# Norms of the second feed-forward, tiles 1 to 4, moved into its first group

## What was changed

The norm of tile 1 leaves the chunks of tile 3: its sums stand ahead of the first group and its scaling goes behind the first three units of tile 0. Sums and root of tiles 2, 3 and 4 stand behind the third unit of tiles 0, 1 and 2; two of their eight scalings follow the fourth unit of that tile, six the first two units of the next. So the scaling of tile 2 no longer stands ahead of the short tile's adds. The squares stay where they were. The sums of tiles 1 to 4 use bank 7, those of tile 0 a bank of the heads' three.

```diff
-        if key[1] == 1 and ti < 3:
+        if key[1] == 1 and ti == 0:
             return turn3(key[0], "nmm", ti)
         return ps[7]
...
         if f == 1:
             heads_over(pe, l)
             pe.wait_ge(dve.done, dve.at("hmt", l, NCH - 1))
+            pe_norm((l, 1), 1)
...
-                if g == 0 and (l, f) != (0, 0) and ti == 0 and jl < 2:
+                if g == 0 and f == 0 and l > 0 and ti == 0 and jl < 2:
                     pe_norm((l, f), 3 + jl)
+                if g == 0 and f == 1 and ti + 2 < NTL and jl == 2:
+                    pe_norm((l, f), ti + 2)
...
-            if t > 1 and s == 1:
-                pe_norm((l, 1), t - 2)
+            if t == 2 and s == 1:
+                pe_norm((l, 1), 0)
...
         if f == 1:
-            act_root((l, 1), 3)
-            act_root((l, 1), 4)
+            act_root((l, 1), 1)
             heads_over(act, l)
...
+                if g == 0 and f == 1 and ti + 2 < NTL and jl == 2:
+                    act_root((l, f), ti + 2)
...
-            if t > 1 and s == 1:
-                act_root((l, 1), t - 2)
+            if t == 2 and s == 1:
+                act_root((l, 1), 0)
...
-                if g == 0 and f == 1 and ti < 2:
-                    for kc in range(2 * jl, 2 * jl + 2):
-                        dve_norm((l, f), 3 + ti, kc)
+                if g == 0 and f == 1 and ti == 0 and jl < 3:
+                    for kc in range(3 * jl, min(3 * jl + 3, NKC)):
+                        dve_norm((l, f), 1, kc)
+                if g == 0 and f == 1 and ti + 2 < NTL and jl == 3:
+                    for kc in range(2):
+                        dve_norm((l, f), ti + 2, kc)
+                if g == 0 and f == 1 and 0 < ti < NTL - 1 and jl < 2:
+                    for kc in range(2 + 3 * jl, 5 + 3 * jl):
+                        dve_norm((l, f), ti + 1, kc)
...
-                if t > 1 and s >= 2:
+                if t == 2 and s >= 2:
                     for kc in range(4 * (s - 2), 4 * (s - 1)):
-                        dve_norm((l, 1), t - 2, kc)
+                        dve_norm((l, 1), 0, kc)
...
         for m in range(NKC):
             dve_out(l, NTL - 2, m)
-        for kc in range(NKC):
-            dve_norm((l, 1), 2, kc)
         for m in range(NKC):
             dve_out(l, NTL - 1, m)
```

More of the change, by code:

```diff
@@ L490, in pe_norm @@
             pe.wait_ge(*bank_freed(l, "nmm", ti))
-        elif f == 1 and ti < 3:
+        elif f == 1 and ti == 0:
             pe.wait_ge(*bank3_freed(l, "nmm", ti))
-        elif ti > 0 and not (f == 1 and ti == 3):
+        elif ti > 0 and not (f == 1 and ti == 1):
             pe.wait_ge(act.done, act.at("nln", key, ti - 1))
```

## The program it belongs to

```python
def rmsnorm(x, g):
    y = x * lax.rsqrt(jnp.mean(x * x, axis=-1, keepdims=True) + EPS) * g
    return y.astype(x.dtype)

def swiglu(x, w_gate, w_up, w_down):
    return (jax.nn.silu(x @ w_gate) * (x @ w_up)) @ w_down

def trunk(x, W, states):
    for l in range(DEPTH):                      # 2 layers
        x = x + 0.5 * swiglu(rmsnorm(x, g_ff1), ff1 weights)
        mix, new_st = mixer(rmsnorm(x, g_mix), W, l, st)   # mLSTM heads beside an RG-LRU
        x = x + mix                             # h @ w_out
        x = x + 0.5 * swiglu(rmsnorm(x, g_ff2), ff2 weights)
    return rmsnorm(x, g_final)
```

## Baseline

| what | us |
|---|---|
| time before, median of 3 runs | 2851.18 |
| profiled execution | 2851.62 |
| its span, slowest core | 2850.5 |
| TensorE busy | 2621.4 (92%) |
| VectorE busy | 1386.3 (49%) |
| ScalarE busy | 815.0 (29%) |
| TensorE busy in 833 to 891 (58.0 us), granted clock 0.94 | 50.49 |
| TensorE busy in 891 to 944 (53.0 us), granted clock 0.87 | 43.26 |
| TensorE busy in 944 to 1008 (64.0 us), granted clock 0.97 | 64.00 |

### One profiled run, no edit

How to read it: one execution, slowest core, us unless ns; L and a number is a source line. 1 busy time by engine, 2 the same in 40 slices (tenths; PEclk the granted TensorE clock), 3 DMA queues, 4 the chain that set the end, 5 groups by cost and what they waited for, 6 DMA issues and landing times.

```text
span 2850.5 us, 41049 instructions; the slowest of 8 cores (2847.2 to 2850.5 us)
## 1 busy us (share of the span) xinstructions
PE 2621.4 (92%) x14608; PEld 1247.1 (44%) x14608; DVE 1386.3 (49%) x2439; ACT 815.0 (29%) x1390; POOL 331.9 (12%) x498
## 2 busy tenths in 40 slices
PE   6899999865998999999999999998659989999997
PEld 2444444422444444444444444443235544444443
DVE  2333255675666354442444144466756655443426
ACT  3301115654444211111220101255545431101013
POOL 0000001242223000000000000022332210000000
PEclk9999999986999999999999999999779989999998
DMA  7422030023003533231212132100310144131203
GB/s 175 75 46 45 16 54 1 1 45 55 1 1 52 96 67 76 59 60 23 45 23 45 23 60 38 17 1 4 61 32 1 31 75 78 53 72 47 45 1 123
DMA packets 36614, 129.76 MB, mean 46 GB/s; under 512 B 8512, under 2 KB 8896, under 8 KB 28736
## 3 DMA queue, kind: packets, MB, share of 16 engines
q0 software_dynamic: 16640, 90.86, 19.1%
q1 hardware_dynamic: 19776, 36.27, 4.1%
HBM read 199.99 MB, written 17.98 MB: 76 GB/s over the span
## 4 chain that ended last, share of the span: by engine, by line
PE 82%; DVE 7%; ACT 5%; issue 4%; POOL 1%; DMA 0%; DVEq 0%; ACTq 0%; SPq 0%; POOLq 0%
PE ps L569 20%; PE ps L574 19%; PE ps L595 19%; PE ps L943 4%; PE ps L733 4%; PE ps L615 3%; PE ps L620 3%; PE ps L761 3%; PE ps L638 2%; PE ps L499 2%; DVE xn L1365 2%; DVE l_xc L1802 1%; DVE l_xc L1831 1%; PE ps L899 1%; PE ps L904 1%
## 5 line engine op out<-in xcount | busy, mean ns | idle before, releaser
L569 PE MATMUL ps<-xn,r 128*128 128x512 bf16 (+1 forms) x3040 | 615.1, 346 | 9.9 <-DVE xn L1365 7.4
L1388 DVE TENSOR_TENSOR f_h<-f_sg,ps 128x512 bf16<-128x512 f32 (+1 forms) x380 | 226.7, 597 | 794.8 <-PE ps L574 733.4
L574 PE MATMUL ps<-xn,r 128*128 128x512 bf16 (+1 forms) x3040 | 610.2, 344 | 0.0
L1031 ACT ACTIVATE f_sg<-ps 128x512 f32<-128x512 f32 (+1 forms) x380 | 199.1, 525 | 1267.2 <-PE ps L569 1149.5
L595 PE MATMUL ps<-f_h,f_r 128*128 128x512 bf16 (+1 forms) x3040 | 551.0, 344 | 1.1 <-DVE x L1410 0.9
L1410 DVE SCALAR_TENSOR_TENSOR x<-ps,x 128x512 f32<-128x512 f32 (+1 forms) x560 | 328.2, 599 | 212.1 <-PE ps L595 203.2
L569 PEld LDWEIGHTS ps<-xn,r 128*128 128x128 bf16 x3040 | 262.9, 99 | 300.3 <-issue 24.6
L574 PEld LDWEIGHTS ps<-xn,r 128*128 128x128 bf16 x3040 | 265.1, 98 | 288.8 <-issue 3.3
L595 PEld LDWEIGHTS ps<-f_h,f_r 128*128 128x128 bf16 x3040 | 261.0, 98 | 288.7 <-issue 1.7
L733 PE MATMUL ps<-xn,r 128*128 128x512 bf16 (+1 forms) x640 | 139.4, 376 | 38.6 <-ACT t_h L1292 9.9
L1365 DVE SCALAR_TENSOR_TENSOR xn<-x,vec,rs 128x512 bf16<-128x512 f32 (+1 forms) x240 | 156.8, 711 | 36.1 <-ACT rs L1003 36.1
(11 more groups left out here) (203 smaller groups left out, 2354.9 us busy)
## 6 DMA issues: line engine op xcount, KB each, us to landing
r<-wgu POOLq DMA_DIRECT2D x44, 1024.0 KB, 15.7
f_r<-wdn POOLq DMA_DIRECT2D x44, 512.0 KB, 10.1
r<-win POOLq DMA_DIRECT2D x8, 1024.0 KB, 13.3
s_F<-sCT SPq DMA_DIRECT2D x16, 512.0 KB, 5.1
oCT<-s_F SPq DMA_DIRECT2D x16, 512.0 KB, 2.8
yT<-x SPq DMA_DIRECT2D x4, 2048.0 KB, 8.8
x<-xT SPq DMA_DIRECT2D x3, 2048.0 KB, 13.4
r<-wlr POOLq DMA_DIRECT2D x4, 1024.0 KB, 13.2
```

Of the source, the lines that this page charges most:

```text
L569: i = pe.e.matmul(pg[:, 0:n], lhsT=wt[:, kc, jj * 128:(jj + 1) * 128], rhs=xn[:, kc, c0:c0 + n], start=(kc == 0), stop=(kc == NKC - 1))
L574: i = pe.e.matmul(pu[:, 0:n], lhsT=wt[:, kc, 256 + jj * 128:256 + (jj + 1) * 128], rhs=xn[:, kc, c0:c0 + n], start=(kc == 0), stop=(kc == ...
L1031: act.e.activation(out=sg[u % 2][:, 0:n], in_=ps[(b0 + 2 * u) % 7][:, 0:n], func=AF.Silu).then_inc(act.done, act.tick("sg", l, f, g, u))
L1388: dve.e.tensor_tensor(out=hg[:, jl, c0:c0 + n], in0=sg[u % 2][:, 0:n], in1=ps[(b0 + 2 * u + 1) % 7][:, 0:n], op=ALU.mult).then_inc(dve.don ...
```

## Forecast, written ahead of the run

TensorE was taken to bound the kernel, waiting for VectorE in the last third of the heads. Gains of 8.5 + 4.5 + 2.5 + 3 = 18.5 us, with about 0.5 us of new waits, led to 2833 us, range 2824 to 2843.

## Measured

New time over old: 0.9914, so faster.

The changed kernel took 2827.35 us (median of 4 runs), the kernel before 2851.32 us in the runs beside it. The ratio is 0.9914, with a 95% interval from 0.99 to 0.9928, so 20.5 to 28.5 us less, 24.5 us by the ratio itself. In some runs the cores of one die ran at a lower clock and took longer; such runs (one of these four) are left out of the ratio and of every median from here on, which gives 2825.8 us for the changed kernel and, over the ten runs beside the experiments, 2851.5 us for the kernel before.

What follows compares the result with a forecast made beforehand.

Steps and rivals of the forecast that it cites:

- The short tile's wait: End of the heads: TensorE's 4.5 us wait per layer, 9.1 in all, should go nearly whole, 8.5 us.
- The waits among tile 3's chunks: Heads, tile 3: 4.5 us gained at `h_vw` in the third chunk, 2.5 us through `h_C` in the fourth.
- The clock: First feed-forward matmuls, slow behind the long wait, and projections before: half the excess and a little, 1.5 us a layer, 3.
- The forecast's price for a norm's sums: TensorE's own work stays the same: a norm's sums cost 1.73 us wherever they stand.
- New waits: Feed-forward's first group: about 0.5 us, since a tile's scalings have several units' time and seven banks let TensorE run ahead.
- The other side: Among the Silus: six roots with table loads, 23 us, all holding TensorE up, would give about 2856 us; slower: 0.03.
- its free banks let it run ahead: Feed-forward's first group: seven banks let TensorE run ahead, given as a reason for new waits of only about 0.5 us.

## Review

### Why the prediction was right, and which term was too small

The forecast was 2833 us, 2824 to 2843; the kernel took 2827.35 us. The direction and the places were right; the gain was 24.0 us instead of 18.5 us by these medians, 24.5 us by the ratio.

**The main cause.** VectorE's list at the end of each layer's heads held 16 wide scalings of the next norm in front of work that TensorE waited for, and each wait was followed by matmuls at TensorE's low clock. The change puts them in the feed-forward's first group. Of this, tile 2's eight scalings ahead of the short tile's adds weigh most: with those eight alone put behind the adds the kernel took 2834.9 us against 2851.5 us, 16.6 us less. With tile 2's norm back in its old place, so that only tile 1's had left the heads, it took 2840.5 us, 11.0 us less. The granted clock around and behind the longest wait rose from 0.68 (935 to 951 us before) to 1.00 (926 to 935 us after, the same work).

**The short tile's wait, forecast 8.5 us.** This is TensorE's wait, at the end of the heads, for the adds behind tile 2's scalings. It was 4.5 us in each layer and it went whole, 9.1 us.

**The waits among tile 3's chunks, forecast 4.5 and 2.5 us.** The one for `h_vw`, the scaled values of a chunk, went whole, 5.0 us over both layers. The one for the state `h_C` only fell from 1.5 to 0.6 us per layer, 1.8 us: behind VectorE, GpSimd's own 1.06 us for it remains.

**The clock, forecast 3 us: the term that was mis-sized.** The forecast took half of the excess of the feed-forward's first eight matmuls (3.57 us against 1.73 us) and a little of the projection before. The low stretch is longer: before, the granted clock was 0.50 from 938 to 947 us, from within the wait to the middle of the first unit. With the 4.5 us wait merely filled by unused matmuls, and its end left where it was, the kernel became 6.9 us faster. From the start of the short projection to the second unit the changed kernel is 7.7 and 7.95 us shorter, of which 4.5 us are the wait, so about 6.6 us in both layers are clock. And the forecast left out that the 2.8 us wait among the chunks does the same: 16 matmuls took 5.32 us behind it and 3.45 us without it, 3.7 us over both layers. Together 10.3 us instead of 3; the fall of TensorE's busy time by 9.7 us with unchanged work is of the same size. So the 4.5 us of waiting cost 7.7 us. The forecast's price for a norm's sums, 1.73 us wherever they stand, came out in effect: tile 1's took 2.99 us behind a gap, but without them the matmuls behind ran slower and only 1.73 us were saved.

The Trainium skill, "TensorE: Matmul & The Clock Gate", section "What's actually happening", gives two levels of this clock, 1.2 GHz after idleness and 2.4 GHz in sustained work. The traces agree: eight matmuls of 512 columns took 1.73 us at a granted clock of 1.00, the first eight behind the wait 3.57 us, mostly at 0.50.

**New waits, forecast 0.5 us in the first group.** There are none there: in the feed-forward's first group, which took in the moved norms, TensorE was busy for 59.00 us of 59.00 us, with VectorE's load up from 21.45 to 32.93 us. A new one stands in the last chunk instead: TensorE waits 1.0 and 1.3 us for `h_hm`, a chunk's normalized output, as tile 2's sums no longer fill that time and VectorE waits for a factor that stands behind a 3.6 us square in ScalarE's list. With tile 2's norm put back this wait was absent.

**The other side, 2856 us.** This was the case that the table loads around six roots, moved among the Silus, hold TensorE up. The loads came: 12 more instructions and 16.3 us more on ScalarE. Each root held it for 4.0 us, 1.28 us of it for each of two loads. TensorE saw nothing of it: it had no gap in the group. That its free banks let it run ahead was the forecast's reason; no run took them away, so the reason is not shown. The Trainium skill, "ScalarE: Activation LUTs", section "What ACT_TABLE_LOAD costs", gives about 1283 ns for the load and 1380 ns more for a drain. The load agrees (1.28 us); no such drain shows around it: the Exp ended at 946.37 us, the load began at 946.39 us, and the Silu followed at 947.68 us. Here the measurement decides.

The sum with the measured terms is 9.1 + 5.0 + 1.8 + 10.3 - 2.3 = 23.9 us, against 23.4 us read from the traces over the end of the heads and the first unit in both layers. The profiled spans differ by 25.7 us. Another 1.8 us was in no term of the forecast: in the second layer's recurrent part, whose instructions stay as they were, TensorE's wait for ScalarE's `f_sg` fell from 3.4 to 2.8 us, and the 10 us behind it ran at a granted clock of 1.00 instead of 0.83. This part of the gain is luck. The range held although the clock term alone was off by 7.3 us: it was 19 us wide, and the waits among the chunks and the new wait together came out 2.0 us worse than forecast, which made up for a part.

Not settled: why that wait got shorter. With tile 1's sums and root alone put back among the chunks the kernel took 2831.5 us, 5.7 us more by medians of three and four runs. The end of the heads explains 2.9 us of it (a low clock that falls behind a wait instead of ahead of it), and another 1.8 us comes mostly from this same wait, 3.2 us there, with the low clock behind it again.

### What to carry to other kernels

Work that is not needed yet, in the list of an engine whose results TensorE is about to wait for, costs its length and then the low clock behind the wait. Price such a wait with the matmuls that follow it, every one above its full-clock time, and do this for each wait (2.2 to 4.5 us here), not only for the longest. Before a gain is put down to a change, compare the places that it does not touch too: here 1.8 us came from one. A stretch in which TensorE has no gap and another engine is busy a third of the time is the place for such work; look, when moving sums out of TensorE's list, whether they had been filling someone else's wait.

### What the runs showed of the hardware that was not expected

- Removing matmuls from a stretch at the low clock saves only their full-clock time. Behind the gap in the second chunk of tile 3, 8 sums and 24 projections took 2.99 + 5.18 = 8.17 us; without the sums the 24 projections took 6.44 us. The difference is 1.73 us, not 2.99 us: the projections took over the low part (granted clock 0.58 from 865.8 to 869.8 us before, 0.81 from 865.8 to 872.5 us after).
- Twenty unused matmuls in each of two waits of 4.5 us made the kernel 6.9 us faster.
- One and the same wait, in code that no run changed, was 3.2 to 3.5 us with the low clock behind it on all cores of three kernels and 2.7 to 2.9 us with full clock behind it on all cores of two. In the kernel with only the adds put ahead, seven cores had the short one; the eighth had 3.4 us and was the slowest core.
- The same low clock can be free or dear by its place: ahead of a wait that another engine ends it hid 1.4 us of slower matmuls, behind that wait it cost about 1.5 us per layer.
